# A hybrid retention and differential-attention step: who multiplies the normed keys, when they are rotated, and where cached keys and constants are loaded

**Trace summary.** How to read it: one execution, slowest core, us unless ns; L and a number is a source line. 1 busy time by engine, 2 the same in 40 slices (tenths; PEclk the granted TensorE clock), 3 DMA queues, 4 the chain that set the end, 5 groups by cost and what they waited for, 6 DMA issues and landing times.

```text
span 707.8 us, 9127 instructions; the slowest of 8 cores (697.5 to 707.8 us)
## 1 busy us (share of the span) xinstructions
PE 608.6 (86%) x2873; PEld 472.4 (67%) x2881; DVE 449.4 (63%) x793; ACT 338.5 (48%) x748; POOL 314.2 (44%) x636
## 2 busy tenths in 40 slices
PE   3575879887688999999999999987999899977595
PEld 2454657665556786778877777765778678855483
DVE  3584556688865676686555553365456658588777
ACT  3374347665653533443544445553353334467450
POOL 5267867878843011001237887784000100243314
PEclk9888989999989999999999999999999999989998
DMA  8953596862614342514255756623225111741330
GB/s 165 288 169 126 197 276 199 269 235 78 220 39 152 96 127 72 157 35 158 68 166 163 241 175 206 216 88 90 86 97 162 47 57 63 233 147 50 121 125 30
DMA packets 41196, 100.68 MB, mean 142 GB/s; under 512 B 4502, under 2 KB 18554, under 8 KB 41148
## 3 DMA queue, kind: packets, MB, share of 16 engines
q1 hardware_dynamic: 35884, 82.67, 37.4%
q0 software_dynamic: 5136, 17.39, 8.5%
q10 hardware_dynamic: 128, 0.03, 0.0%
HBM read 90.34 MB, written 9.74 MB: 141 GB/s over the span
## 4 chain that ended last, share of the span: by engine, by line
PE 21%; POOL 14%; DVE 7%; issue 5%; ACT 3%; POOLq 0%; DVEq 0%; ACTq 0%
PE ps_z L1652 4%; PE ps_z L1654 4%; PE ps_z L1653 4%; POOL sb_dk_buf L1110 2%; PE ps_score L1715 2%; DVE sb_row_sum L1255 1%; ACT sb_p_all L940 1%; POOL sb_dk_buf L1109 1%; PE ps_os L1753 1%; POOL sb_sk L1072 1%; PE ps_score L1695 1%; POOL sb_p_all L1072 1%; PE ps_inner L1739 1%; PE ps_score L1706 1%; PE ps_score L1696 1%
## 5 line engine op out<-in xcount | busy, mean ns | idle before, releaser
L1652 PE MATMUL ps_z<-sb_w_hi,sb_x_hi 128*128 128x512 f32 x576 | 249.7, 433 | 29.1 <-DVE sb_x_lo L1233 16.7
L1653 PE MATMUL ps_z<-sb_w_lo,sb_x_hi 128*128 128x512 f32 x576 | 232.3, 403 | 0.0
L1654 PE MATMUL ps_z<-sb_w_hi,sb_x_lo 128*128 128x512 f32 x576 | 232.2, 403 | 0.0
L1233 DVE TENSOR_TENSOR sb_x_lo<-sb_x_raw,sb_x_hi 128x512 fp32r<-128x512 f32 x144 | 107.7, 750 | 101.0 <-ACT sb_x_hi L737 99.3
L1652 PEld LDWEIGHTS ps_z<-sb_w_hi,sb_x_hi 128*128 128x128 f32 x576 | 112.9, 196 | 66.5 <-issue 15.0
L1654 PEld LDWEIGHTS ps_z<-sb_w_hi,sb_x_lo 128*128 128x128 f32 x576 | 112.5, 195 | 26.0
L737 ACT CAST sb_x_hi<-sb_x_raw 128x512 fp32r<-128x512 f32 x144 | 89.1, 620 | 80.8 <-PE ps_z L1654 56.0
L1653 PEld LDWEIGHTS ps_z<-sb_w_lo,sb_x_hi 128*128 128x128 f32 x576 | 113.1, 196 | 19.1
L1137 POOL TENSOR_TENSOR sb_sk<-sb_sk,sb_turned_part 128x128 f32<-128x128 f32 x20 | 10.6, 530 | 130.4 <-DVE sb_turned_part L1324 130.3
L1137 POOL TENSOR_TENSOR sb_sk<-sb_sk,sb_z_sq 128x128 f32<-128x128 f32 x20 | 11.3, 563 | 124.8 <-DVE sb_z_sq L1324 124.4
L864 ACT ACTIVATE sb_p_all<-ps_score,sb_block_stats 128x1024 f32<-128x1024 f32 x24 | 26.8, 1116 | 72.5 <-DVE sb_block_stats L1342 72.5
(11 more groups left out here) (313 smaller groups left out, 1131.9 us busy)
## 6 DMA issues: line engine op xcount, KB each, us to landing
sb_x_raw<-x_turned SPq DMA_DIRECT2D x72, 512.0 KB, 4.2
sb_p_all<-x_rows SPq DMA_DIRECT2D x18, 512.0 KB, 5.7
sb_w_raw<-w_all SPq DMA_DIRECT2D x14, 512.0 KB, 6.2
sb_v_d<-w_all SPq DMA_DIRECT2D x12, 512.0 KB, 7.5
sb_p_all<-w_all SPq DMA_DIRECT2D x10, 512.0 KB, 6.8
out_k<-sb_dk_buf SPq DMA_DIRECT2D x16, 256.0 KB
out_v<-sb_v_d SPq DMA_DIRECT2D x8, 512.0 KB
sb_table<-c_rope_ret SPq DMA_DIRECT2D x37, 64.0 KB, 3.8
```

Of the source, the lines that this page charges most:

```text
L1233: dve.tensor_tensor(x_lo[n % X_RING][:], x_raw[x % 2][:, 4 * half:4 * half + 4, :], x_hi[n % X_RING][:], ALU.subtract).then_inc(x_low, 1)
L1652: pe.matmul(z[:], hi(c), w_hi[w % W_RING][:], start=(c == 0), stop=False)
L1653: pe.matmul(z[:], hi(c), w_lo[w % W_RING][:], start=False, stop=False)
L1654: last = pe.matmul(z[:], lo(c), w_hi[w % W_RING][:], start=False, stop=(c == DC - 1))
```

**Old kernel.**

- median of 3 runs: 710.28 us (708.38 to 711.94)
- profiled execution, its own time: 709.58 us
- its span, slowest core: 707.8 us (cores 697.5 to 707.8)
- busy: TensorE, VectorE, ScalarE, GpSimd: 608.6, 449.4, 338.5, 314.2 us
- TensorE busy in 0 to 17 and 17 to 35 us: 6.19 and 11.31 us, clock 1.00 and 0.81
- TensorE busy in 110 to 130 and 130 to 150 us (G_D0): 18.86 and 16.93 us, clock 1.00
- TensorE and VectorE busy in 260 to 300 us (G_R0): 37.17 and 25.88 us
- constants on GpSimd's queue: 16 issues, 0.56 to 0.60 us each for most, from 1.63 to 10.4 us

**Reference program.**

```python
def project(h, w_in, pos, g_q, g_k):            # h = rms_norm(x), 2048 x 1024 prompt, 8 samples of one token
    z = jnp.einsum('bld,de->ble', h, w_in)      # 1024 x 4096, eight groups of 512 columns
    rq, rk, rv, rg, dq, dk, dv, dg = jnp.split(z, offs, axis=-1)
    rq = rope(rq.reshape(B, L, 4, 128), pos, 1e4, 128)
    rk = rope(rk.reshape(B, L, 4, 128), pos, 1e4, 128) * 128 ** -0.5
    dq = rope(rms_norm(dq.reshape(B, L, 4, 2, 64), g_q), pos, 5e5, 16)
    dk = rope(rms_norm(dk.reshape(B, L, 4, 2, 64), g_k), pos, 5e5, 16)

def diff_attend(q, q_pos, k, k_pos, v, lam):    # prompt: causal; sample: 4096 cached keys by page table
    s = jnp.einsum('bqhcd,bkhcd->bhcqk', q, k) * 64 ** -0.5
    p = jax.nn.softmax(jnp.where(mask, s, -1e30), axis=-1)
    return jnp.einsum('bhqk,bkhe->bqhe', p[:, :, 0] - lam * p[:, :, 1], v)

def reference(...):
    o_ret, S_p = retention_prompt(rq, rk, rv)   # chunkwise-recurrent
    o_diff = diff_prompt(dq, dk, dv, lam)
    yp = merge(yp, o_ret, o_diff, rg, dg, ...)  # norms, SiLU gates, output projection, + x
    # the same for each sample, with cached keys, values and state; dk, dv and S are outputs too
```

**Modification.** Who multiplies the keys, slots, places, loads and constants.

The two multiplies of normed key pairs go from GpSimd to VectorE (at the end of the slot in which GpSimd finds the roots), and GpSimd rotates a slot later, in both diff passes. In G_D0 the normed keys have four places instead of two; the two new ones lie in a half of `p_all`, so that the ring of early cached keys has three places instead of four. 8 cached-key loads instead of 12 are scored in G_D0, 8 instead of 4 in G_R0. GpSimd issues its fetches at the end of a slot. The constants come as one packed load and two small ones on SyncE's queue in place of 16 on GpSimd's, two weight loads move ahead of the first row loads, and ScalarE runs a first Exp ahead of its work.

```diff
+PACKED = [("ident", P), ("ret_mask", STEP), ("rope_diff", NROW * 2 * HALF_ROT), ("dec_k", (NT + 1) * NH), ("dec_q", 3 * NH),
+          ("own", NH + HC), ("q_norm_g", DH), ("k_norm_g", DH), ("ret_out_g", P), ("diff_out_g", P)]
-LATE = 12
-KEYS_AT = [FIRST[G_D0] + 3 + (NT - 3) * x // LATE for x in range(LATE)] + [FIRST[G_R0] + 3 + 2 * x for x in range(LOADS - LATE)]
+LATE = 8
+EARLY_RING = 3
+KEYS_AT = [FIRST[G_D0] + 3 + (NT - 3) * x // LATE for x in range(LATE)] + [FIRST[G_R0] + x for x in (1, 2, 3, 5, 6, 8, 9, 11)]
+DK_SLOTS = 4
+PAIR_INDEX = {b: n for n, b in enumerate(b for b in range(len(BATCHES)) if is_pair(b))}
+SCALE_AT = {BATCHES[b][-1] + 1: b for b in PAIR_INDEX}
+def dk_slot(b):
+    return (b - 2) % DK_SLOTS if UNITS[BATCHES[b][0]][0] == G_D0 else b % 2
+    dk_places = [dk_buf[:, 0], dk_buf[:, 1]] + [p_all[:, 1, 0, 512 * i:512 * (i + 1)].rearrange("p (i x) -> p i x", i=2) for i in range(2)]
@@ key_place @@
-            return cache_place[g % CACHE_RING], key_loaded[g % CACHE_RING], 16 * (g // CACHE_RING + 1)
+            return cache_place[1 + g % EARLY_RING], key_loaded[g % EARLY_RING], 16 * (g // EARLY_RING + 1)
@@ SyncE, start @@
         load_x(1)
+        for pair in range(4, 6):
+            load_w(pair)
         load_rows(0)
         load_rows(1)
-        for pair in range(4, 6):
+        sp.dma_start(packed[:], io["c_packed"]).then_inc(consts_in, 16)
+        sp.dma_start(page_lane[:], io["page_lane"]).then_inc(consts_in, 16)
+        sp.dma_start(lam_in, io["lambdas"].rearrange("p (i d) -> p i d", d=DH)).then_inc(consts_in, 16)
+        for pair in range(6, 8):
             load_w(pair)
         load_x(3)
-        for pair in range(6, 8):
-            load_w(pair)
@@ ScalarE @@
-            if b >= 4 and i == 0 and r != TILE_S:
-                act.wait_ge(k_stored[b % 2], 16 * ((b - 2) // 2))
-                ...
+            if u == FIRST[G_D1]:
+                act.wait_ge(keys_used, LOADS)
+            if is_pair(b) and i == 0 and earlier_in_slot(b) is not None:
+                x = earlier_in_slot(b)
+                act.wait_ge(k_stored[dk_slot(b)], stored_by(x))
+                act.wait_ge(part_low, D_TURN_INDEX["k", 0 if BATCHES[x][0] < FIRST[G_RQ] else 1, rows_of_batch(x)[1]] + 1)
...
+        act.wait_ge(ones_ready, 1)
+        act.activation(lam_s[:], ones[:, 0:2], ACT.Exp)
@@ GpSimd, head_norms @@
+            if is_pair(b):
+                pool.sem_inc(k_norms_ready, 1)
+                return
             x = head_rows(b)
             link(pool.tensor_tensor(x, x, bc(nt_y[:, 0:n].unsqueeze(2), [P, n, DH]), ALU.mult))
             link(pool.tensor_tensor(x, x, bc(gqk[:, 1:2, :], [P, n, DH]), ALU.mult))
@@ GpSimd, rope @@
+            elif is_pair(b):
+                pool.wait_ge(k_scaled, PAIR_INDEX[b] + 1)
@@ GpSimd, start and slots @@
-        for dst, name in ((ident[:], "c_ident"), (ret_mask[:], "c_ret_mask"),
-                          ...
-            pool.dma_start(dst, io[name]).then_inc(consts_in, 16)
-        ...
-            gather_ahead(s)
             for b, us in enumerate(BATCHES):
                 norms_at = S_NORM_AT[0 if us[0] < FIRST[G_RQ] else 1] if b >= 2 and len(us) == 1 else us[-1] + 1
                 if norms_at == s:
                     head_norms(b)
-                if norms_at + (1 if b < 2 else 0) == s:
+                if norms_at + (1 if b < 2 or is_pair(b) else 0) == s:
                     rope(b)
+            gather_ahead(s)
@@ VectorE @@
+        def scale_keys(b):
+            dve.wait_ge(k_norms_ready, PAIR_INDEX[b] + 1)
+            x = head_rows(b)
+            link(dve.tensor_tensor(x, x, bc(nt_y[:, 0:8].unsqueeze(2), [P, 8, DH]), ALU.mult))
+            dve.tensor_tensor(x, x, bc(gqk[:, 1:2, :], [P, 8, DH]), ALU.mult).then_inc(k_scaled, 1)
...
             attend(s, 1)
+            if s in SCALE_AT:
+                scale_keys(SCALE_AT[s])
             for g in key_loads(s):
```

More of the change, by code:

```diff
@@ L182 @@
 T_PER_PAIR, S_PER_PAIR = 6, 12
-CONSTS = 16
-LATE = 12
-KEYS_AT = [FIRST[G_D0] + 3 + (NT - 3) * x // LATE for x in range(LATE)] + [FIRST[G_R0] + 3 + 2 * x for x in range(LOADS - LATE)]
+PACKED = [("ident", P), ("ret_mask", STEP), ("rope_diff", NROW * 2 * HALF_ROT), ("dec_k", (NT + 1) * NH), ("dec_q", 3 * NH),
+          ("own", NH + HC), ("q_norm_g", DH), ("k_norm_g", DH), ("ret_out_g", P), ("diff_out_g", P)]
+PACKED_AT = {n: sum(w for _, w in PACKED[:i]) for i, (n, _) in enumerate(PACKED)}
+PACKED_WIDTH = sum(w for _, w in PACKED)
+LATE = 8
+EARLY_RING = 3
+KEYS_AT = [FIRST[G_D0] + 3 + (NT - 3) * x // LATE for x in range(LATE)] + [FIRST[G_R0] + x for x in (1, 2, 3, 5, 6, 8, 9, 11)]
+DK_SLOTS = 4
 STATS_AT = KEYS_AT[-1] + 1
@@ L195, with is_pair, stored_by, earlier_in_slot @@
 RET_NORM_AT = FIN_AT[1] + 1
+def is_pair(b):
+    return b >= 2 and len(BATCHES[b]) == 2
+PAIR_INDEX = {b: n for n, b in enumerate(b for b in range(len(BATCHES)) if is_pair(b))}
+SCALE_AT = {BATCHES[b][-1] + 1: b for b in PAIR_INDEX}
+def dk_slot(b):
+    return (b - 2) % DK_SLOTS if UNITS[BATCHES[b][0]][0] == G_D0 else b % 2
+def stored_by(b):
+    return 16 * len([x for x in range(2, b + 1) if is_pair(x) and dk_slot(x) == dk_slot(b)])
+def earlier_in_slot(b):
+    return max((x for x in range(2, b) if is_pair(x) and dk_slot(x) == dk_slot(b)), default=None)
 DIFF_NORM_AT = OWN_AT + 3
@@ L289, in shape_constants @@
     wide = np.arange(A_UNIT)
+    own = np.concatenate([own_head, own_map], axis=1)
+    packed = {
+        "ident": np.eye(P, dtype=f),
+        "ret_mask": (idx[:, None] <= CORES * np.arange(STEP)[None, :] + core).astype(f),
+        "rope_diff": np.concatenate([rope(r, 500000.0, 2 * HALF_ROT) for r in rows], axis=1),
+        "dec_k": np.concatenate(dec_k, axis=1).astype(f),
+        "dec_q": np.concatenate(dec_q, axis=1).astype(f),
+        "own": own,
+    }
     return {
-        "c_ident": np.eye(P, dtype=f),
+        "c_packed": np.concatenate([packed[n] for n, w in PACKED[:len(packed)]], axis=1),
         "c_causal": np.where(wide[None, :] <= CORES * idx[:, None] + core, 0.0, MASKED).astype(f),
-        "c_ret_mask": (idx[:, None] <= CORES * np.arange(STEP)[None, :] + core).astype(f),
         "c_rope_ret": np.stack(rope_ret),
[L295 to L299, removed]
     }
@@ L307, in program @@
     psum = lambda n, w=512: ctx.enter_context(nc.psum_tensor(f"ps_{n}", [P, w], F32))
-    ident = sb("ident", [P, P])
+    packed = sb("packed", [P, PACKED_WIDTH])
+    part = lambda n, w: packed[:, PACKED_AT[n]:PACKED_AT[n] + w]
+    ident = part("ident", P)
     ident_r = sb("ident_r", [P, P], F32R)
@@ L314, in program @@
     causal = sb("causal", [P, A_UNIT], BF16)
[L315 to L319, removed]
+    ret_mask = part("ret_mask", STEP)
+    rope_diff = part("rope_diff", NROW * 2 * HALF_ROT).rearrange("p (r a f) -> p r a f", r=NROW, a=2)
+    dec_k = part("dec_k", (NT + 1) * NH).rearrange("p (r h) -> p r h", h=NH)
+    dec_q = part("dec_q", 3 * NH).rearrange("p (r h) -> p r h", h=NH)
+    own = part("own", NH + HC)
     own_head, own_map = own[:, 0:NH], own[:, NH:]
@@ L325, in program @@
     row_sum = [sb(f"row_sum{i}", [P, 512]) for i in range(2)]
-    gqk = sb("gqk", [P, 2, DH])
-    gout = sb("gout", [P, 2, P])
+    gqk = part("q_norm_g", 2 * DH).rearrange("p (i d) -> p i d", i=2)
+    gout = part("ret_out_g", 2 * P).rearrange("p (i e) -> p i e", i=2)
     neg_lam = sb("neg_lam", [P, 1])
     lam_s = sb("lam_s", [P, 2])
-    pages = sb("pages", [P, LOADS], I32)
-    lane = sb("lane", [P, 1], I32)
+    page_lane = sb("page_lane", [P, LOADS + 1], I32)
+    pages, lane = page_lane[:, 0:LOADS], page_lane[:, LOADS:LOADS + 1]
     w_raw = [sb(f"w_raw{i}", [P, 2, 512]) for i in range(2)]
@@ L465, in program @@
     q_norms_ready, q_scaled = sem("q_norms_ready"), sem("q_scaled")
-    k_stored, v_stored = [sem(f"k_stored{i}") for i in range(2)], sem("v_stored")
+    k_stored, ks_stored, v_stored = [sem(f"k_stored{i}") for i in range(DK_SLOTS)], sem("ks_stored"), sem("v_stored")
+    k_norms_ready, k_scaled = sem("k_norms_ready"), sem("k_scaled")
     part_high, part_low, d_turned, d_kept = sem("part_high"), sem("part_low"), sem("d_turned"), sem("d_kept")
@@ L476, in program @@
     state_loaded, state_new, state_stored, fin_stored = (sem(n) for n in ("state_loaded", "state_new", "state_stored", "fin_stored"))
-    key_loaded, value_loaded = ([sem(f"{n}_loaded{i}") for i in range(k)] for n, k in (("key", CACHE_RING + 2), ("value", CACHE_RING)))
+    key_loaded, value_loaded = ([sem(f"{n}_loaded{i}") for i in range(k)] for n, k in (("key", EARLY_RING + 2), ("value", CACHE_RING)))
     keys_used, vals_used = sem("keys_used"), sem("vals_used")
@@ L497, in key_place @@
         if g < LATE:
-            return cache_place[g % CACHE_RING], key_loaded[g % CACHE_RING], 16 * (g // CACHE_RING + 1)
+            return cache_place[1 + g % EARLY_RING], key_loaded[g % EARLY_RING], 16 * (g // EARLY_RING + 1)
         i, n = (g - LATE) % 2, (g - LATE) // 2
```

(63 more changed lines are left out.)

**Estimate beforehand.** GpSimd was taken to set the pace of both diff passes, 15.4 us a pair. Gains of 12 us (G_D0), 3 (G_D1) and 2 (start), less 1 (G_R0), make 16 of 710.3 us: 694 us predicted, range 684 to 705.

**After the run.** The edit cost 4.5% of the run time.

The changed kernel took 743.5 us in the median (741.92 to 744.15, 4 runs) against 710.99 us before: a ratio of 1.0447, with an interval of 1.0425 to 1.0469. It is 32.5 us slower, where 16 us less was forecast. The profiled execution took 743.79 us, with a span of 741.8 us on the slowest core.

What follows compares the result with a forecast made beforehand.

Steps and rivals of the forecast that it cites:

- VectorE's wait for the roots: Diff passes: VectorE waits at the end of every second slot for roots taking 5.5 us; part of that reaches TensorE.
- the first diff pass would run at about 13 us a pair and gain 12 us: First diff pass: about 13 us a pair instead of 15, some 12 us gained for seven pairs with the shorter tail.
- The size of the gain without that wait: First diff pass: some 12 us gained; GpSimd's period falls to about 12.5 us as multiplies and four fetches leave it.
- TensorE's need: Diff passes: TensorE needs about 12 us for a pair of key tiles, against GpSimd's 15.4 us.
- GpSimd set the pace of the first diff pass: Both diff passes: a pair of key tiles takes GpSimd 15.4 us, multiply to multiply, and it hardly rests between.
- The strongest way to the other side: Eight slots of each diff pass: VectorE's root waits delay low parts 2 us each, near 722 us; slower: 0.07.
- The start: Kernel start: 16 issues and their traffic out of the way of the first weights give 2 us.
- The second diff pass: G_D1: TensorE idles 7.5 us from 400 to 500 us, of which the change gives 3 us.
- Four more scoring loads in the first retention pass: G_R0: the four loads put there cost 1 us, as VectorE has a third of its time free.

**Why the prediction was wrong.**

The main cause, outright: moved to the end of VectorE's slot, the key multiplies stop VectorE, which runs in a fixed order, until GpSimd has its reciprocal roots; those roots wait for row squares that ScalarE makes last in the same slot; and TensorE then waits for VectorE. This ring cost 31 us in the first diff pass, 135.8 to 166.9 us. With this one move put into the old kernel the time was 740.9 us, with it undone in the new kernel 718.0 us. With the row squares a slot earlier and the multiplies left in place it was 712.4 us, and 25.7 of the 31 us came back: most of the loss is the wait for those squares.

- **That VectorE's wait for the roots is only as long as the roots take, 5.5 us, and that the first diff pass would run at about 13 us a pair and gain 12 us.** This step failed. The prediction named the wait and said that "part of that wait will reach TensorE", but its sum has at most half a microsecond a pair for it, and it did not ask what else the roots wait for. The code had it (the roots of a pair carry the norms of two later row tiles), and so had GpSimd's timeline of before, in which one pair of that pass begins after 5.23 us of waiting for ScalarE's squares and another after 1.50 us:

```profile
108.13 0.22 POOL L1100 TENSOR_SCALAR sb_nt_x<-sb_ms 128x2 f32<-128x2 f32 x1 [5.23 <-ACT sb_p_all L758]
...
153.65 1.18 POOL L1100 TENSOR_SCALAR sb_nt_x<-sb_ms 128x2 f32<-128x2 f32 x1 [1.50 <-ACT sb_p_all L758]
```

  Measured: 20 us a pair, VectorE idle for 6.75 us ahead of its multiplies, TensorE for 4.60.
- **The size of the gain without that wait, 12 us.** Too large as well. With the squares a slot earlier and the multiplies a slot later a pair took 13.6 us and the pass 125.9 us, 9.9 less than before; but the squares a slot earlier alone took 4.2 us off that pass in the old kernel, so some 6 us are the offload's (an estimate, the difference of the two). TensorE's need was put at 12 us a pair; it was busy for 19.2 of 20 us at 13.6 us a pair, which makes about 13 (an estimate).
- **That GpSimd set the pace of the first diff pass, 15.4 us a pair.** Right in the main, but it did rest: on the profiled core its multiplies started 18.9, 15.1, 15.4 and 16.0 us apart from 94.98 to 160.31, with the waits for squares shown above. Row squares earlier in the old kernel shortened the pass by 4.2 us and left the kernel's time at 710.6 us. With the multiplies off GpSimd and both waits out of the way, the kernel took 702.9 us, 1.2% below before.
- **The strongest way to the other side, 2 us in each of eight slots of both diff passes, 722 us, with a chance of 7% for any slowdown.** Its own terms, 32 us lost and 16 gained, add up to 726 us and not to 722. The mechanism was the right one, and the cost was too small. It was 4 us a pair, and in the first diff pass alone. The second diff pass has no row norms in its roots; VectorE waited there too, 20.7 us in all on the profiled core, but the pass took 109.3 us against 109.5.
- **The start, 2 us.** The query pass's row product came 3.0 us earlier (35.7 to 32.7 us, mean of the cores). The packed constants, the order of the first loads and the early Exp changed together, and no run separates them.
- **The second diff pass, 3 us of 7.5 us in which TensorE idled from 400 to 500 us.** The reading was wrong: on that core this pass ran from 352.1 to 462.4 us and the second retention pass followed. In the whole diff pass TensorE idled 2.5 us, and of the 7.5 us of the window 1.3 lay in it and 6.2 behind it (windows of the kernel before: length, busy TensorE, its weight loads, VectorE, ScalarE, GpSimd, clock, DMA):

```profile
352.10:462.40 110.30, 107.84 (x524) 81.87 (x523) 57.50 (x99) 54.97 (x124) 79.04 (x154) 0.98 0.61 188
462.40:500.00 37.60, 31.39 (x145) 22.70 (x145) 20.16 (x39) 18.13 (x41) 21.46 (x53) 1.00 0.30 91
```

  That the size came out is luck in part: the diff pass kept its length, and the second retention pass lost 2.7 us, 157.9 to 155.2. With the multiplies back on GpSimd it took 158.4 us again.
- **Four more scoring loads in the first retention pass, 1 us.** Too small: the pass took 2 to 3 us more in the kernels that have these loads and whose clock was full there (158.3 us with the multiplies back on GpSimd, 157.3 us with the squares early, 155.1 before), and 155.2 us with the multiplies alone moved. VectorE had a third of its time free on average, but the loads stand in its order ahead of low parts that TensorE needs. That these loads are the cause is argued from this; no run moved them alone.
- **Left out: a lower clock of TensorE.** In the profiled run of the changed kernel the first retention pass took 158.6 us on two cores and 167.5 us on two others, at granted clocks of 0.99 and 0.81 between 225 and 345 us. The mean over the cores is 5.6 us above the 157.3 us of the kernel with the squares early.

The sum, by means of the cores: 31.1 in the first diff pass, 7.8 in the first retention pass (some 2 to 3 us as in the kernels with the same loads, the rest clock), less 3.0 at the start and 2.7 in the second retention pass, is 33.2 us; measured are 32.5.

The Trainium skill, PSUM — Partial Sum Buffer, section "Engine vs sequencer instructions", calls the queues of ScalarE, VectorE and GpSimd strictly first in, first out. The trace agrees: a high part was ready at 132.17 us, and VectorE, held by its multiply, took its low part at 137.38.

**What to carry to other kernels.**

Before work moves onto an engine that feeds the bottleneck in a fixed order, follow its operand back through every wait of its producer, not only the one that gives the work its name; a batched small operation waits for its latest member. Where the operand comes late in a slot, put the consumer a slot later, or take the late member out of the batch: either correction alone gave back 26 to 30 us of 31 in the pass, and only both together made the kernel faster than before. Before a window is read as one stage, check where the stage begins and ends. An engine's busy time says how much it can take, not when; a ring of waits shows itself in a window where every engine rests.

**What the runs showed of the hardware that was not expected.**

In the changed kernel the granted clock of some cores stayed at 0.81 long after the stalls, on a TensorE that was almost never idle. The windows over all cores, 225 to 345 us, first cores 0 and 4 of the kernel before, then cores 0, 1, 4 and 5 of the changed one (length, busy TensorE, its weight loads, VectorE, ScalarE, GpSimd, clock, DMA):

```profile
225.00:345.00 120.00, 115.99 (x604) 94.85 (x608) 79.51 (x164) 46.55 (x102) 14.98 (x27) 1.00 0.36 108
...
225.00:345.00 120.00, 115.65 (x605) 94.52 (x606) 79.64 (x164) 46.54 (x102) 15.32 (x28) 1.00 0.36 109
```

```profile
225.00:345.00 120.00, 114.46 (x503) 93.64 (x502) 76.40 (x138) 44.32 (x98) 24.04 (x50) 0.81 0.35 112
...
225.00:345.00 120.00, 113.40 (x500) 92.51 (x499) 76.45 (x138) 44.63 (x99) 26.20 (x52) 0.81 0.39 113
...
225.00:345.00 120.00, 108.70 (x537) 86.43 (x540) 84.65 (x158) 48.46 (x109) 28.04 (x56) 0.99 0.37 113
225.00:345.00 120.00, 110.06 (x558) 88.23 (x556) 84.41 (x161) 46.44 (x104) 24.48 (x54) 0.99 0.39 117
```

The clock went by pairs of cores: a mean of 0.81 on cores 0 and 1, 0.89 on 2 and 3, 0.99 on 4 and 5, 0.93 on 6 and 7. The means between are mixtures in time. Shorter windows show one level, 0.81, and then full clock, here core 2 and core 6 of the changed kernel:

```profile
218.00:288.00 70.00, 64.56 (x277) 51.35 (x279) 44.47 (x87) 29.50 (x67) 20.56 (x43) 0.81 0.36 105
290.00:312.00 22.00, 19.32 (x97) 15.25 (x96) 14.30 (x28) 7.90 (x17) 3.85 (x6) 1.00 0.26 79
```

```profile
217.00:267.00 50.00, 44.39 (x191) 34.04 (x189) 33.21 (x60) 23.47 (x53) 18.98 (x41) 0.81 0.34 107
270.00:345.00 75.00, 69.15 (x358) 55.75 (x357) 53.41 (x105) 28.36 (x63) 10.39 (x18) 1.00 0.41 122
```

Cores 0 and 1 kept 0.81 until 348 us, 2 and 3 until 289, 6 and 7 until 268; cores 4 and 5 never had it. On cores 2, 3, 6 and 7 it was there from within the first diff pass, for instance from 145 to 157 us on core 6. Cores 0 and 1 did 503 and 500 matmuls in 120 us where the others shown did 537 to 605. The line of the product of the high parts, on cores 0 and 4 of the changed kernel from 240 to 340 us (ns: least, median, most), shows no matmul at its full rate on core 0:

```profile
L1703 PE MATMUL ps_z<-sb_w_hi,sb_x_hi x66: 432/434/677, 239.6 to 339.4; 128*128 128x512 f32 x66
```

```profile
L1703 PE MATMUL ps_z<-sb_w_hi,sb_x_hi x76: 387/397/882, 239.9 to 339.9; 128*128 128x512 f32 x76
```

The Trainium skill, TensorE: Matmul & The Clock Gate, section "Seeing it yourself", tells of a third level beside 1.2 and 2.4 GHz: a peak-current limiter takes a whole die to 13/16 of the clock, 81.2%, once a third core of it runs dense matmuls, and holds it there while the load lasts. The level agrees with the trace: 0.81 is neither 1.2 nor 2.4 GHz, and the shortest matmuls shown took 432 ns on core 0 against 387 on core 4, 12% more and not twice as long. The rest does not agree in these runs: before the change all eight cores had TensorE busy for 115 us or more of these 120 us at a clock of 1.00, in the changed kernel the level came and went by pairs of cores, and it ended on cores 0 and 1 while their TensorE was still busy. What brings it on is not settled. The long stalls ahead of it are not enough: with the multiplies alone moved in the old kernel the stalls were as long, and in the same stretch the clock was 0.97 to 1.00 and the pass 155.2 us. It was no matter of one execution either: over whole executions the cores' mean clock was 0.889 to 0.909 in the other three of the changed kernel, and 0.923 to 0.941 in the four with the multiplies alone moved.
